# Half of the expert weights cast to bf16 in DRAM, and one ring of four weight slots

**Trace summary.** One profiled execution on the slowest core, in us unless ns is written; L12 is line 12 of the kernel. 1 busy time (PEld: TensorE's weight loads), 2 busy tenths in 40 slices (PEclk: granted clock), 3 DMA queues, 4 the chain that ended last, 5 costly groups with the idle time before them and its releaser, 6 DMA issues.

```text
span 4611.1 us, 68748 instructions; the slowest of 8 cores (4569.5 to 4611.1 us)
## 1 busy us (share of the span) xinstructions
PE 3879.5 (84%) x26388; PEld 2036.1 (44%) x26388; DVE 1886.1 (41%) x2668; ACT 2141.3 (46%) x2657; POOL 810.7 (18%) x658
## 2 busy tenths in 40 slices
PE   4898799999896888799999888008998999999998
PEld 2444455555343444355555444004444444444443
DVE  4879533433133699634333233992111111111111
ACT  4777789887133677798898232001111111111111
POOL 0333200000321233300000322001211211122111
PEclk9879899999998899899999999559999999999999
DMA  5333300001875333301000775606999999999997
GB/s 116 51 53 60 67 32 17 32 17 29 88 131 141 64 62 60 81 18 32 17 32 1 92 133 105 109 0 103 169 169 169 170 169 171 168 169 168 170 168 122
DMA packets 374878, 429.53 MB, mean 93 GB/s; under 512 B 230688, under 2 KB 232992, under 8 KB 374560
## 3 DMA queue, kind: packets, MB, share of 16 engines
q0 software_dynamic: 338416, 311.49, 47.7%
q1 hardware_dynamic: 34560, 112.34, 6.9%
q10 hardware_dynamic: 1584, 1.30, 0.1%
HBM read 602.26 MB, written 83.95 MB: 149 GB/s over the span
## 4 chain that ended last, share of the span: by engine, by line
PE 76%; DVE 10%; ACT 5%; issue 4%; DMA 3%; another core or an unknown queue 2%; POOL 0%; ACTq 0%; DVEq 0%; SPq 0%; POOLq 0%
PE pb L324 22%; PE psp L324 19%; PE pb L821 11%; PE pb L1333 10%; PE psp L803 7%; PE psp L811 2%; PE psp L812 2%; DVE idxu_u L1369 2%; PE psp L470 2%; DVE vals_u L1367 2%; DVE work_u L1372 2%; DMA xb_u<-x 1%; DVE ob_u L864 1%; ACT E_u L851 1%
## 5 line engine op out<-in xcount | busy, mean ns | idle before, releaser
L851 ACT ACTIVATE E_u<-psp,far_t_u 128x1024 bf16<-128x1024 f32 x1024 | 1065.0, 1116 | 145.5 <-PE psp L812 115.3
L821 PE MATMUL pb<-Vh_u,E_u 128*128 128x129 bf16 x8192 | 660.8, 222 | 42.6 <-DVE ob_u L864 33.8
L821 PEld LDWEIGHTS pb<-Vh_u,E_u 128*128 128x128 bf16 x8192 | 495.2, 98 | 235.0 <-issue 206.7
L324 PE MATMUL psp<-xgT_u,gu_u 128*128 128x512 bf16 x2048 | 486.4, 391 | 79.4 <-DMA gu_u<-w_up_e 78.3
L324 PE MATMUL pb<-xgT_u,gu_u 128*128 128x512 bf16 x2048 | 468.9, 382 | 0.0
L1333 PE MATMUL pb<-dn_u,hgT_u 128*128 128x512 bf16 x2048 | 450.6, 380 | 3.2 <-DVE hgT_u L1402 3.2
L803 PE MATMUL psp<-qT_u,kT_u 64*128 64x512 bf16 x2048 | 402.4, 385 | 52.2 <-DMA Vh_u<-v_scr 28.5
L324 PEld LDWEIGHTS psp<-xgT_u,gu_u 128*128 128x128 bf16 x2048 | 203.6, 100 | 336.5 <-issue 107.4
L324 PEld LDWEIGHTS pb<-xgT_u,gu_u 128*128 128x128 bf16 x2048 | 202.6, 99 | 249.7 <-issue 14.2
L1333 PEld LDWEIGHTS pb<-dn_u,hgT_u 128*128 128x128 bf16 x2048 | 198.4, 98 | 236.7 <-issue 6.3
L1347 ACT ACTIVATE silu_u<-pb 128x512 f32<-128x512 f32 x128 | 76.4, 597 | 470.9 <-PE pb L324 470.9
(11 more groups left out here) (175 smaller groups left out, 5754.3 us busy)
## 6 DMA issues: line engine op xcount, KB each, us to landing
gu_u<-w_gate_e POOLq DMA_DIRECT2D x64, 1024.0 KB, 41.2
gu_u<-w_up_e POOLq DMA_DIRECT2D x64, 1024.0 KB, 52.4
dn_u<-w_down_e POOLq DMA_DIRECT2D x64, 1024.0 KB
xb_u<-x SPq DMA_DIRECT2D x32, 512.0 KB, 6.1
wpc_u<-w_in POOLq DMA_DIRECT2D x64, 256.0 KB, 5.2
xres_u<-x SPq DMA_DIRECT2D x32, 512.0 KB, 5.0
out<-xres_u SPq DMA_DIRECT2D x32, 512.0 KB, 3.2
v_scr<-vst_u SPq DMA_DIRECT2D x16, 516.0 KB, 2.6
```

The source lines that it names most:

```text
L324: ins = P.e.matmul(bank, l, r, start=(i == 0), stop=(i == n - 1))
L821: ins = P.e.matmul(o_reg(i), Eb[u % NEB][:, i * 128:(i + 1) * 128], Vh[h % 2][:, kc, :], start=(n == 0 and i % 3 == 0), stop=(n == 15 and ...
L851: A.e.activation(out=Eb[u % NEB][:], in_=spair[u % 2][:], func=AF.Exp, bias=far_t[:, col:col + 1]).then_inc(ACc.sem, ACc.up(("exp", s, u)))
```

**Timings so far.**

| what | before |
|---|---|
| median of 3 runs (range) | 4712.42 us (4601.35 to 4889.63) |
| profiled execution, its own time | 4612.7 us |
| its span, slowest core | 4611.1 us |
| PE busy | 3879.5 us (84%) |
| ACT busy | 2141.3 us (46%) |
| DVE busy | 1886.1 us (41%) |
| HBM read, written, by this core | 602.26 MB, 83.95 MB |
| chain that ended last, PE's share | 76% |

**Computes.**

```python
def _ec_moe(xn, w_router, w_gate, w_up, w_down):
    cap = EC_CAPACITY_FACTOR * S // N_EXPERTS                 # 256
    aff = jax.nn.softmax(jnp.einsum("bsd,de->bse", xn.astype(jnp.float32),
                                    w_router.astype(jnp.float32)), axis=-1)
    vals, idx = lax.top_k(aff.transpose(0, 2, 1), cap)
    xg = jax.vmap(lambda xs, ix: xs[ix])(xn, idx)
    hg = jax.nn.silu(jnp.einsum("becd,edf->becf", xg, w_gate)) * jnp.einsum("becd,edf->becf", xg, w_up)
    ye = jnp.einsum("becf,efd->becd", hg, w_down) * vals[..., None].astype(xn.dtype)
    return jax.vmap(lambda ix, yb: jnp.zeros((S, D), yb.dtype).at[ix.reshape(-1)].add(yb.reshape(-1, D)))(idx, ye)
```

**Modification.** Eight experts, those with odd numbers, get a bf16 copy of their weights in DRAM. GpSimd issues the copies, DRAM to DRAM with the cast, 24 DMAs in the att stage of each sequence, behind the loads of the att stage's own. Loads of odd experts read the copies and wait for all of them. The three buffers become a ring of four slots of the same size, and a segment is loaded when the matmuls of the segment four before it are done.

```diff
@@ -95,6 +95,12 @@
     q_scr = nc.dram_tensor("q_scr", [NSEQ, NH, 128, S], BF16).ap()
     k_scr = nc.dram_tensor("k_scr", [NSEQ, NH, 128, S], BF16).ap()
     v_scr = nc.dram_tensor("v_scr", [NSEQ, NH, 128, 16 * 129], BF16).ap()
+    wg_bf = nc.dram_tensor("wg_bf", [NE // 2, D, DFF], BF16).ap()
+    wu_bf = nc.dram_tensor("wu_bf", [NE // 2, D, DFF], BF16).ap()
+    wd_bf = nc.dram_tensor("wd_bf", [NE // 2, DFF, D], BF16).ap()
+    wg_bf_r = wg_bf.rearrange("e (c p) f -> e p c f", p=128)
+    wu_bf_r = wu_bf.rearrange("e (c p) f -> e p c f", p=128)
+    wd_bf_r = wd_bf.rearrange("e (c p) d -> e p c d", p=128)
     w_in_r = w_in_d.rearrange("(c p) n -> p c n", p=128)
     w_pa_r = w_pa_d.rearrange("(c p) n -> p c n", p=128)
     w_pl_r = w_pl_d.rearrange("(c p) n -> p c n", p=128)
@@ -120,7 +126,7 @@
         d_wx, d_wy, d_wq, d_wk, d_wv = count("wx_ld"), count("wy_ld"), count("wq_ld"), count("wk_ld"), count("wv_ld")
         d_qs, d_ks, d_vs = count("q_st"), count("k_st"), count("v_st")
         d_strip, d_qkv, d_p4w, d_wo = count("strip_ld"), ring("qkv_ld", 2), ring("p4_w", 2), count("wo_ld")
-        d_gw, d_uw, d_dnw = ring("gate_ld", 2), ring("up_ld", 2), count("down_ld")
+        d_seg, d_pc = [ring("seg_a_ld", 4), ring("seg_b_ld", 4)], count("precast_st")
         d_xg, d_sc = ring("gather", 4), ring("scatter", 4)
 
         P, A, V, G, Y = Queue(nc.tensor), Queue(nc.scalar), Queue(nc.vector), Queue(nc.gpsimd), Queue(nc.sync)
@@ -1185,8 +1191,7 @@
 
         so.close()
         p5 = ExitStack()
-        gu = [sb(p5, f"gu{i}", [128, 16, 1024], BF16) for i in range(2)]
-        dn = sb(p5, "dn", [128, 16, 1024], BF16)
+        wseg = [sb(p5, f"wseg{i}", [128, 16, 1024], BF16) for i in range(4)]
         idxT = sb(p5, "idxT", [128, 2, 32], I32)
         idxTf = sb(p5, "idxTf", [128, 2, 32], F32)
         valT = sb(p5, "valT", [128, 2, 32], F32)
@@ -1205,16 +1210,26 @@
         p5.close()
         NSEG = 3 * NE
 
-        def seg_slot(k):
-            return dn if k % 3 == 2 else gu[k % 3]
-
         def seg_src(k, i, n):
 
             e, part = k // 3, k % 3
             if part == 2:
-                return w_down_r[e, :, i:i + n, :]
-            w = w_gate_r if i < 8 else w_up_r
-            return w[e, :, i % 8:i % 8 + n, part * 1024:(part + 1) * 1024]
+                w = wd_bf_r[e // 2] if e % 2 else w_down_r[e]
+                return w[:, i:i + n, :]
+            if e % 2:
+                w = (wg_bf_r if i < 8 else wu_bf_r)[e // 2]
+            else:
+                w = (w_gate_r if i < 8 else w_up_r)[e]
+            return w[:, i % 8:i % 8 + n, part * 1024:(part + 1) * 1024]
+
+        def pool_precast(s):
+
+            for j in range(s * 4, s * 4 + 4):
+                for o, w in ((wg_bf, w_gate_d), (wu_bf, w_up_d), (wd_bf, w_down_d)):
+                    n = w.shape[1] // 2
+                    for i in range(2):
+                        G.e.dma_start(out=o[j, i * n:(i + 1) * n, :], in_=w[2 * j + 1, i * n:(i + 1) * n, :]).then_inc(
+                            d_pc.sem, d_pc.up(j, 16))
 
         def after_segment(Q, k):
 
@@ -1222,11 +1237,13 @@
 
         def pool_moe():
             def load(k):
-                if k >= 3:
-                    after_segment(G, k - 3)
+                if k >= 4:
+                    after_segment(G, k - 4)
+                if k // 3 % 2:
+                    G.wait_ge(d_pc, NE // 2 - 1)
                 for i in range(4):
-                    q = d_dnw if k % 3 == 2 else (d_gw if i < 2 else d_uw)[k % 3]
-                    G.e.dma_start(out=seg_slot(k)[:, i * 4:(i + 1) * 4, :], in_=seg_src(k, i * 4, 4)).then_inc(q.sem, q.up(k, 16))
+                    q = d_seg[i // 2][k % 4]
+                    G.e.dma_start(out=wseg[k % 4][:, i * 4:(i + 1) * 4, :], in_=seg_src(k, i * 4, 4)).then_inc(q.sem, q.up(k, 16))
 
             def gather(e):
                 for st in range(4):
@@ -1249,7 +1266,7 @@
                                        in_=ye[st][:], in_offset=None, compute_op=ALU.add).then_inc(
                                            d_sc[st].sem, d_sc[st].up(e, 16))
 
-            for k in range(3):
+            for k in range(4):
                 load(k)
             G.wait_ge(DVc, "idxT")
             gather(0)
@@ -1261,8 +1278,8 @@
                         for st in range(4):
                             scatter(e - 1, st)
                     k = e * 3 + part
-                    if k + 3 < NSEG:
-                        load(k + 3)
+                    if k + 4 < NSEG:
+                        load(k + 4)
             for st in range(4):
                 scatter(NE - 1, st)
             for st in range(4):
@@ -1305,16 +1322,16 @@
                 for fi in range(16):
                     n = e * 16 + fi
                     k = e * 3 + fi // 8
-                    w = gu[fi // 8]
+                    w = wseg[k % 4]
                     fs = slice(fi % 8 * 128, (fi % 8 + 1) * 128)
                     bg, bu = banks[2 + n % 2 * 2], banks[3 + n % 2 * 2]
                     if fi % 8 == 0:
-                        P.wait_ge(d_gw[fi // 8], k)
+                        P.wait_ge(d_seg[0][k % 4], k)
                     if n >= 2:
                         P.wait_ge(ACc, ("silu", n - 2))
                     mm8(bg, [(w[:, dc, fs], xgT[:, dc, :]) for dc in range(8)]).then_inc(PEc.sem, PEc.up(("bg", n)))
                     if fi % 8 == 0:
-                        P.wait_ge(d_uw[fi // 8], k)
+                        P.wait_ge(d_seg[1][k % 4], k)
                     if n >= 2:
                         P.wait_ge(DVc, ("hg", n - 2))
                     mm8(bu, [(w[:, 8 + dc, fs], xgT[:, dc, :]) for dc in range(8)]).then_inc(PEc.sem, PEc.up(("bu", e, fi)))
@@ -1323,7 +1340,8 @@
                     tokens(e + 1, 1)
                 P.wait_ge(DVc, ("hg", e * 16 + 15))
                 k = e * 3 + 2
-                P.wait_ge(d_dnw, k)
+                for q in d_seg:
+                    P.wait_ge(q[k % 4], k)
                 for st in range(4):
                     for dh in range(2):
                         last = (e, st - 1, dh) if st > 0 else (e - 1, 3, dh)
@@ -1331,7 +1349,7 @@
                             P.wait_ge(ACc if dh == 0 else DVc, ("ye", *last))
                         for fi in range(16):
                             ins = P.e.matmul(banks[6 + dh], hgT[:, fi, st * 128:(st + 1) * 128],
-                                             dn[:, fi, dh * 512:(dh + 1) * 512], start=(fi == 0), stop=(fi == 15))
+                                             wseg[k % 4][:, fi, dh * 512:(dh + 1) * 512], start=(fi == 0), stop=(fi == 15))
                         ins.then_inc(PEc.sem, PEc.up(("dn", e, st, dh)))
                     if st < 2 and e + 1 < NE:
                         tokens(e + 1, st + 2)
@@ -1438,7 +1456,7 @@
             after_stage(G, ("lru", s))
             after_qkv(G, s)
             V.wait_ge(ACc, ("end", ("lru", s)))
-            sp_att(s), pe_att(s), act_att(s), dve_att(s), pool_att(s)
+            sp_att(s), pe_att(s), act_att(s), dve_att(s), pool_att(s), pool_precast(s)
             after_qkv(V, s)
             pe_post_early(s), pe_att_end(s)
             stage_end(("att", s))
```

**Estimate beforehand.** Full DMA engines were taken to bound the expert stage, with PE setting the pace after the change. 4611 us less 108 there plus 16 in attention gave 4519, rounded to 4515 us, range 4450 to 4625 us.

**Outcome.** The edit cost 10.9% of the run time.

The changed kernel took 5416.83 us in the median of 4 runs (5088.92 to 5535.91) against 4656.89 us (4595.63 to 4889.63) in the median of 4 runs for the kernel before. Some executions of every kernel here have four or more cores at a lower clock and are longer; without them the ratio is 1.1095, with a 95% interval of 1.0969 to 1.1222, so the change is 11% slower, and the profiled execution (5324.86 us, span 5323.2 us), which is one of them, is read on core 0, which has a span of 5077.4 us at clock 0.887. Of the kernel before, core 0 is the slowest core, with 4611.1 us.

What follows compares the result with a forecast made beforehand.

Steps and rivals of the forecast that it cites:

- What bounds the expert stage: Expert stage: 16 full DMA engines cost PE waits and clock; 108 us of 143 us could be won.
- That the DMAs would keep up: Expert stage: with uncast loads at half cost or less, an expert pair needs about three quarters of its DMA time.
- The fourth slot: Expert stage: the extra buffer slot evens out the two kinds of experts, so PE sets the pace at full clock.
- That the casts fit in attention: Attention stage: 50.3 MB of casts per sequence take about 355 us at 142 GB/s, within 620 us.
- The rival that had them outlast attention: Attention: casts take 1060 us per sequence, delaying post's weights; time above 5000 us; slower by over 2% had chance 0.12.
- The cost to attention: Attention, heads' starts: q, k, v loads slow behind the casts, mostly hidden; 8 us per sequence, 16 us in all.
- The sum without that step: Whole kernel: 4611 - 108 + 16 = 4519 us, rounded to 4515 us.

**Why the prediction was wrong.**

The forecast was a kernel about 2% faster, and it came out 11% slower. The main cause of the measured outcome is one load of the attention stage, the 192 KB bias strip of the next head. With the casts all issued at once it landed 150 us after its issue instead of at most 10.2 us; DVE, which has the strip's work ahead of the copies that free PSUM for PE, waited 554.2 us for strips over the two sequences where it had waited 2.2 us. PE's wait for these copies grew by 533.0 us, 93% of the 575.7 us by which the expert stage began later. With the same casts in the same 32 KB pieces, but issued three per head and away from the moments when a head's loads are issued, the kernel took 4514.5 us, 2.1% less than the kernel before (95% interval 1.2% to 3.0%).

- **What bounds the expert stage** was right. The forecast was that full DMA engines cost PE both waits and clock there, and that 108 us could be won. The stage took 109.4 us less on core 0 and 90.5 to 113.8 us less on cores 1 to 3, at clock 1.00 and with PE busy 498.01 us of 500.
- **That the DMAs would keep up** was right: with half of the experts read as bf16, the DMA share fell from 1.06 to 0.87 and the waits for weights ended. The fourth slot was given a part in it, and none is shown: with the ring of four slots alone and all weights read as float32, the stage was 13.3 us shorter on core 0 and 5 us in the mean of eight cores that differ by 30 us either way, and PE's wait only moved from the weights (78.3 us) to the gathered tokens (82.0 us).
- **That the casts fit in attention** was right, and their rate was overrated. The forecast had 355 us per sequence at 142 GB/s; the last casts landed some 490 us after the first was issued, 50.3 MB in 490 us or 103 GB/s. That is still inside the 620 us of the stage. The rival that had them outlast attention and hold up the next stage's weights did not happen: PE's wait for these weights in the first sequence was 12.8 us in all with the casts spread over the heads and 12.7 us with all of them issued at once in rows of 4 KB, against 13.0 us before.
- **The cost to attention was the step that failed**, and it failed by its kind as well as its size. The prediction said that the loads of q, k and v get slower behind the casts, mostly hidden by double buffering, at 8 us per sequence. It measured 285.5 and 292.6 us in the two att stages. Two things were missed. First, the loads that were named are indeed hidden up to a head's 75 us, but a fourth goes with them, the strip, which is last in SyncE's order and whose user DVE comes to it about 10 us after its issue (615.9 against 605.3 us), so what it takes beyond that ends up on PE's path. Second, the delay was not worked out, and it does not follow from the bytes moved. It follows the size of the other queue's pieces: each load of 8 rows per engine waited 34.5 us beside pieces of 32 KB, 20.3 us beside 16 KB and 6.2 us beside 4 KB, at nearly the same GB/s, and four of them stand in line. Casts in rows of 4 KB brought the strip to 32.6 us and the kernel to 4751 us, 2.9% above the kernel before; with the strip's load put ahead of q, k and V as well, it took 4521 us. The 8 us were near what the casts cost where no backlog meets the loads: with the casts spread over the heads the att stages were 6.5 and 8.6 us longer than before.
- **The sum without that step** holds: 4611 us before, less 108 in the expert stage, plus 16 in attention, 4519 us, was forecast, and the two kernels in which the strip's wait is nearly gone, one with 4 KB rows and the strip's load first, one with the casts spread over the heads, took 4521.1 and 4514.5 us.

On the turns the Trainium skill says, in DMA: Bandwidth & Descriptors, section Queues, rings and completion order, that each DMA engine goes round the queues that have work and switches only after a whole packet, of typically about 9 to 17 descriptors. This case's runs agree that the two queues take turns by count and not by bytes. A load of 8 rows waited for 7.7 cast pieces of 32 KB, 9 of 16 KB or 11 of 4 KB, around the low end of that figure, and the runs do not tell whether the engine changes after each piece or after a group of that size.

**What to carry to other kernels.**

Work moved into an idle stretch is not free because the average is low: list every load that shares the DMA engines there, and for each one the slack between its issue and the first instruction that needs it. Here the load with the least slack, 10 us, and not the largest transfer set the cost. The copies of contiguous memory from DRAM to DRAM went out in pieces of 32 KB here, and a backlog of them delayed every load of the other queue by 34.5 us; issue such copies in small doses between the moments when others load, or cut them into short rows and put the load with the least slack first. To put DVE's strip work behind the copies that PE waits for was not tried. A large expected gain that comes out as a loss need not be wrong: here the gain of 109 us was there, under a loss of 576 us elsewhere.

**What the runs showed of the hardware that was not expected.**

- A load's delay beside a backlog of the other queue went by the size of the other queue's pieces and not by the load's own bytes: 192 KB and 516 KB loads, both of 8 rows per engine, took the same step of 34 to 35 us. Loads with another number of rows were not tried.
- The backlog was slower than single casts. The 24 casts of 2 MB in line moved about 103 GB/s; spread over the heads, most casts ran by themselves, and those of `w_down` landed 13.8 us after their issue in the median, 2.1 MB or about 152 GB/s. From 500 to 1100 us the DMA share was 0.87 at 107 GB/s with all casts issued at once in 16 KB pieces, and 0.57 at 106 GB/s with the casts spread. The reason was not looked for.
- The expert stage ran for 1000 us on end with PE busy 99.6% at clock 1.00, where the kernel before had clock 0.96 beside short waits; the clock came back with the waits gone.
